# One transformer block on one core: q/k staging, v's last groups, w_out's low parts and the routing chain rearranged together

### Which function is being tuned?

```python
def reference(x, ...):                       # x: 1 x 1024 x 1024, float32
    hn = rms_norm(h, norm1_g)
    x_lru, g_lru, q, k, v = split(hn @ w_in) # 5 parts of 512 columns
    y_lru = rms_norm(rg_lru(conv(x_lru), ...) * gelu(g_lru), lru_out_g)
    q, k = rms_norm(q, q_norm_g), rms_norm(k, k_norm_g)   # 4 heads x 2 maps x 64
    o = diff_attention(q, k, v, lam, slopes) # softmax(map 0) - lam * softmax(map 1), times v
    y_att = rms_norm(o, sub_norm_g) * (1.0 - lambda_init)
    h = h + concat([y_lru, y_att]) @ w_out
    hn2 = rms_norm(h, norm2_g)
    # hier_moe: router logits from hn2, top-1 of 4 groups, top-2 of its 4 experts, gates by softmax
    for e in range(16):
        y += gate[:, e:e + 1] * ((silu(hn2 @ w_g[e]) * (hn2 @ w_u[e])) @ w_d[e])
    return h + y
```

### What was edited?

Six edits are made at once:

- q and k pass through three stage buffers instead of two, and v's last two weight units are split before the last two q/k normalizations on VectorE rather than behind them; on TensorE the last of q/k's small products goes behind `y_norm(2)` and `y_norm(3)`.
- v's groups 6 and 7 are computed inside attention's loop, ahead of the scores of items 1 and 2; their evacuations follow the exponentials of items 0 and 1. The weights buffer of attention (`pr`) and `w_out` get new places for that.
- All low parts of `w_out` are made by VectorE; GpSimd made six of the eight.
- TensorE transposes `h` itself, not the normalized rows: the norm's gain is multiplied into the router's weights once, its row scale is applied when the logits are read. The last block's residual is added in two halves.
- The first expert's first two low parts are made by VectorE right after the last logits product, before the logits are read; ScalarE starts the high parts earlier.
- In the lists, the gates are split into a high and a low part and summed by single-pass products; the token list is finished before the gates' operands; two copies go; the loads of the tile count move behind the first tile's transposes.

```diff
-    st_lo = at("st_lo", A1 + 10256, [P, 2, HALF])
-    st_hi = at("st_hi", A1 + 11280, [P, 2, HALF], F32R)
+    ST = 3
+    st_lo = at("st_lo", A1 + 9232, [P, ST, HALF])
+    st_hi = at("st_hi", A1 + 10768, [P, ST, HALF], F32R)
...
+        WOUT_LOW_AT = [t + 1 for t in WOUT_AT[:NM]] + [NI + 2, NI + 2]
...
# gpsimd
-            def wout_low(kk):
-                pool.wait_ge(wout_hi, kk + 1)
-                nc.gpsimd.tensor_tensor(wol[kk][:], wout[:, kk, :], woh[kk][:].bitcast(F32), ALU.subtract).then_inc(wout_lo, 1)
-                pool.wait_ge(wout_lo, kk + 1)
...
             gather()
-            pool.wait_ge(lists_ready, 2)
-            nt1 = pool.value_load(tiles_i[0:1, 1:2], min_val=NE - 1, max_val=MAX_TILES - 1)
...
             next_rows(2)
+            pool.wait_ge(lists_ready, 2)
+            nt1 = pool.value_load(tiles_i[0:1, 1:2], min_val=NE - 1, max_val=MAX_TILES - 1)
...
# scalar
+                        if j >= 4 * NM - 2 and j < 4 * NM:
+                            unit_high(j + 4)
...
+                if t < 2:
+                    v_out(NB - 2 + t)
                 if 0 <= t - 2 < NI:
                     t_out("w", t - 2)
...
             act.wait_ge(op_done, NB)
-            act.wait_ge(r_done, NB)
...
-            act.wait_ge(lists_ready, 2)
-            nt = act.value_load(tiles_i[0:1, 0:1], min_val=NE, max_val=MAX_TILES)
...
# vector
+                        if j == 4 * NM - 2:
+                            unit_low(4 * NM + 2)
+                            unit_low(4 * NM + 3)
                         dve.wait_ge(qk_rms, j + 1)
                         step(V.reciprocal(rt[:, j % 2, :], rt[:, j % 2, :]))
...
-                        if j >= 2:
-                            dve.wait_ge(qk_stored[j % 2], 32 * (j // 2))
+                        if j >= ST:
+                            dve.wait_ge(qk_stored[j % ST], 32 * (j // ST))
...
             for t in range(NI + 8):
+                for kk in range(NM + 2):
+                    if WOUT_LOW_AT[kk] == t:
+                        wout_low(kk)
...
+            V.tensor_tensor(wr[:], wr[:], g2c.unsqueeze(2).to_broadcast([P, KD, NR]), ALU.mult).then_inc(wr_scaled, 1)
...
+                        dve.wait_ge(op_half, 1)
+                        V.tensor_tensor(h[:, b % 2, 0:HALF], src[:, 0:HALF], xr[:, b % 2, 0:HALF], ALU.add).then_inc(h_half, 1)
+                        dve.wait_ge(op_done, NB)
+                        V.tensor_tensor(h[:, b % 2, HALF:D], src[:, HALF:D], xr[:, b % 2, HALF:D], ALU.add).then_inc(h_ready, 1)
...
                     dve.wait_ge(r_done, bb + 1)
-                    V.tensor_tensor(lg[:, bb, :], ps[:, 6 + bb % 2, 0:NR], br[:], ALU.add).then_inc(logits_ready, 1)
+                    if bb == NB - 1:
+                        for c in range(2):
+                            low(0, c, c + 1)
+                    V.scalar_tensor_tensor(out=lg[:, bb, :], in0=ps[:, 6 + bb % 2, 0:NR], scalar=rs[:, bb:bb + 1], in1=br[:],
+                                           op0=ALU.mult, op1=ALU.add).then_inc(logits_ready, 1)
...
-            step(V.tensor_copy(srow[:], srow_i[:]))
-            step(V.tensor_copy(scol[:], scol_i[:]))
...
-            for j in range(2):
-                V.tensor_tensor(lval[:, j, :, :], leq[:, j, :, :], gates[:, j, :].unsqueeze(2).to_broadcast(each),
-                                ALU.mult).then_inc(list_operands, 1)
             dve.wait_ge(list_mm, 1)
...
+            step(V.tensor_copy(gates_hi[:], gates[:]))
+            step(V.tensor_tensor(gates_lo[:], gates[:], gates_hi[:].bitcast(F32), ALU.subtract))
             for j in range(2):
+                for half, part in enumerate((gates_hi, gates_lo)):
+                    V.tensor_tensor(lval[:, j, :, half, :], leq[:, j, :, :], part[:, j, :].bitcast(F32).unsqueeze(2).to_broadcast(each),
+                                    ALU.mult).then_inc(list_operands, 1)
...
+            x_low(1)
             for j in range(3):
-                for c in range(NC):
+                for c in range(2 if j == 0 else 0, NC):
                     low(j, c, c + 1)
-                    if (j, c) == (0, 2):
-                        x_low(1)
...
# tensor
-            qk_norm(4 * NM - 1)
             y_norm(2)
             y_norm(3)
+            qk_norm(4 * NM - 1)
...
-            for b in range(NB):
+            for b in range(NB - 2):
+                v_group(b)
...
                 if t < NI:
+                    if t in (1, 2):
+                        v_group(NB - 3 + t)
...
-            def second_norm_transposed(b):
-                pe.wait_ge(hn2_ready, b + 1)
+            def h_transposed(b):
+                if b < NB - 1:
+                    pe.wait_ge(h_ready, b + 1)
+                else:
+                    pe.wait_ge(h_half, 1)
...
-            for n, (value, bank) in enumerate(((lfrm, 2), (lval, 3))):
-                for j in range(2):
-                    pe.wait_ge(list_operands, 2 * n + j + 1)
...
-            pe.wait_ge(lists_ready, 2)
-            nt = pe.value_load(tiles_i[0:1, 0:1], min_val=NE, max_val=MAX_TILES)
+            for j in range(2):
+                pe.wait_ge(list_operands, 2 * j + 4)
+                for b in range(NB):
+                    last = mm_(ps[:, 5, 0:64], lrow[:, j, b, :], lval[:, j, b, :, :].rearrange("p h n -> p (h n)"),
+                               start=(j == 0 and b == 0), stop=(j == 1 and b == NB - 1))
...
             rows_transposed()
+            pe.wait_ge(lists_ready, 2)
+            nt = pe.value_load(tiles_i[0:1, 0:1], min_val=NE, max_val=MAX_TILES)
```

More of the change, by code:

```diff
@@ L98, in build_block, with pr @@
     junk = at("junk", A3, [P, D])
-    pr = at("pr", A0 + 4096, [P, 3, 2, T])
+    prs = [at("pr0", A0 + 4096, [P, 2, T]), at("pr1", A2 + 4096, [P, 2, T]), at("pr2", A0 + 8192, [P, 2, T])]
+    pr_first = {0: at("pra", A3 + 1024, [P, 2, P]), 2: at("prb", A3 + 1280, [P, 2, 2 * P])}
+    def pr(t, cc, w0, w1=None):
+        lo, hi = (0, w0) if w1 is None else (w0, w1)
+        return pr_first.get(t, prs[t % 3])[:, cc, lo:hi]
     wT = at("wT", A0 + 10240, [P, 2, T])
@@ L105, in build_block, with wout @@
     yatt = at("yatt", A0, [P, NM, T])
-    wout = at("wout", A2 + 4096, [P, KD, D])
+    wout_a = at("wout_a", A0 + 6144, [P, 2, D])
+    wout_b = at("wout_b", A2 + 6144, [P, KD - 2, D])
+    def wout(kk):
+        return wout_a[:, kk, :] if kk < 2 else wout_b[:, kk - 2, :]
     woh = [at(f"woh{kk}", A1 + 4112 + D * kk, [P, D], F32R) for kk in range(KD)]
-    wol = [at(f"wol{kk}", A2 + 4096 + D * kk, [P, D], F32R) for kk in range(KD)]
+    wol = [at(f"wol{kk}", (A0 + 6144 if kk < 2 else A2 + 4096) + D * kk, [P, D], F32R) for kk in range(KD)]
     yh = [at(f"yh{gr}", A2 + 16384 + 2048 * gr, [P, 2, NM, P], F32R) for gr in range(2)]
@@ L116, in build_block @@
     h = at("h", A0 + 4096, [P, 2, D])
-    hn2 = at("hn2", A0 + 6144, [P, 2, D])
+    hn2 = at("hn2", A2 + 4096, [P, 2, D])
     hn2T = at("hn2T", A0 + 8192, [P, 2, KD, P])
@@ L148, in build_block @@
     gates = route("gates", [P, 2, NB])
+    gates_hi = route("gates_hi", [P, 2, NB], F32R)
+    gates_lo = route("gates_lo", [P, 2, NB], F32R)
     tfull = route("tfull", [P, NE, NB])
@@ L159, in build_block @@
     lfrm = at("lfrm", A0 + 2048, [P, 2, NB, 32], F32R)
-    lval = at("lval", A0 + 2560, [P, 2, NB, 32])
-    leq = at("leq", A0 + 3072, [P, 2, NB, 32])
+    lval = at("lval", A0 + 2560, [P, 2, NB, 2, 32], F32R)
+    leq = at("leq", A0 + 3584, [P, 2, NB, 32])
     NC = 4
@@ L195, in build_block @@
     vrow = at("vrow", A1 + 4112 + 6144, [P, P])
-    NV = 39
-    vc = const("vc", [P, 40])
+    NV = 47
+    vc = const("vc", [P, 48])
+    g2c = vc[:, 39:47]
     CW, CB, BA, BX, LAM, LG, QG, KG, SG = 0, 16, 20, 24, 28, 32, 36, 37, 38
@@ L277, in build_block @@
         qk_lo = sem("qk_lo")
-        qk_stored = [sem(f"qk_stored{i}") for i in range(2)]
+        qk_stored = [sem(f"qk_stored{i}") for i in range(ST)]
         heads_loaded = [sem(f"heads_loaded{i}") for i in range(2)]
@@ L300, in build_block @@
         op_done = sem("op_done")
+        op_half = sem("op_half")
+        h_half = sem("h_half")
+        wr_scaled = sem("wr_scaled")
         h_ready = sem("h_ready")
@@ L367, in x_bank, with v_bank @@
             return 2 * b if b < 4 else 4 + 2 * (b % 2)
+        def v_bank(b):
+            return b % 4 if b < NB - 2 else b
         def through(g):
@@ L408, in _ @@
             sp_.dma_start(vrow[SG:SG + 1, :], sub_norm_g).then_inc(vec_landed, 16)
+            sp_.dma_start(vrow[SG + 1:SG + 1 + KD, :], norm2_g[0].rearrange("(k c) -> k c", c=P)).then_inc(vec_landed, 16)
             for ap, row in ((q_norm_g, QG), (k_norm_g, KG)):
@@ L421, in load_head @@
             def load_head(hh):
-                for jj in (2 * NM + 2 * hh, 2 * NM + 2 * hh + 1):
-                    sp_.wait_ge(qk_stored[jj % 2], 32 * (jj // 2 + 1))
+                for jj in (2 * hh, 2 * hh + 1, 2 * NM + 2 * hh, 2 * NM + 2 * hh + 1):
```

(139 more changed lines are left out.)

30 lines of the change are left out of this document (13 added, 17 removed).

### Where does the old version spend its time?

How to read it: one execution, slowest core, us unless ns; L and a number is a source line. 1 busy time by engine, 2 the same in 40 slices (tenths; PEclk the granted TensorE clock), 3 DMA queues, 4 the chain that set the end, 5 groups by cost and what they waited for, 6 DMA issues and landing times.

```text
span 1021.0 us, 13348 instructions
## 1 busy us (share of the span) xinstructions
PE 933.4 (91%) x4415; PEld 760.9 (75%) x4416; DVE 656.8 (64%) x868; ACT 506.8 (50%) x741; POOL 149.7 (15%) x169
## 2 busy tenths in 40 slices
PE   5999999997999886999975899999999999999983
PEld 4877767774878876888865688888888888888872
DVE  6654448886718999432327667767676777778651
ACT  7356554343127787342224264646465656665530
POOL 1000000111200115400000111212231212122221
PEclk9999999999999999899985899999999999999996
DMA  8111112347638710342342698897979696969712
GB/s 255 50 42 42 42 41 83 124 140 196 156 93 234 146 30 1 123 153 105 115 167 105 213 291 294 283 333 260 343 231 370 213 374 196 375 205 378 240 41 42
DMA packets 91397, 181.87 MB, mean 178 GB/s; under 512 B 12861, under 2 KB 33378, under 8 KB 91362
## 3 DMA queue, kind: packets, MB, share of 16 engines
q1 hardware_dynamic: 81602, 146.80, 42.6%
q0 software_dynamic: 9760, 34.61, 13.4%
HBM read 150.98 MB, written 30.41 MB: 178 GB/s over the span
## 4 chain that ended last, share of the span: by engine, by line
PE 79%; DVE 8%; ACT 6%; issue 4%; DMA 2%; POOL 0%; SPq 0%; DVEq 0%; ACTq 0%; POOLq 0%
PE ps L1522 39%; PE ps L1295 14%; PE ps L1390 9%; PE ps L1376 4%; PE ps L1506 2%; DVE pr L1051 2%; ACT pr L786 2%; PE ps L1456 1%; PE ps L1420 1%; DVE rt L993 1%; PE ps L1407 1%; PE ps L1529 1%; DMA qk_rows<-st_lo 1%; PE ps L1432 1%; DMA xs_a<-in_x 1%
## 5 line engine op out<-in xcount | busy, mean ns | idle before, releaser
L1211 DVE TENSOR_TENSOR wlo<-raw,whi 128x1024 fp32r<-128x1024 f32 x192 | 225.0, 1220 | 49.2 <-ACT whi L830 27.9
L830 ACT ACTIVATE whi<-raw 128x1024 fp32r<-128x1024 f32 x192 | 197.7, 1058 | 79.3 <-PE ps L1522 74.3
L1522 PE MATMUL ps<-whi,xTh 128*128 128x512 f32 x384 | 153.9, 401 | 4.8 <-DVE xTl L1217 4.8
L1522 PE MATMUL ps<-whi,xTl 128*128 128x512 f32 x384 | 152.0, 396 | 0.0
L1522 PE MATMUL ps<-wlo,xTh 128*128 128x512 f32 x384 | 151.0, 393 | 0.0
L1295 PE MATMUL ps<-hnTh,wih 128*128 128x512 f32 x256 | 108.9, 425 | 0.0
L1295 PE MATMUL ps<-hnTl,wih 128*128 128x512 f32 x256 | 101.6, 397 | 0.0
L1295 PE MATMUL ps<-hnTh,wil 128*128 128x512 f32 x256 | 101.5, 396 | 0.0
L1522 PEld LDWEIGHTS ps<-whi,xTh 128*128 128x128 f32 x384 | 72.6, 189 | 20.4 <-DVE xTl L1217 2.8
L1522 PEld LDWEIGHTS ps<-whi,xTl 128*128 128x128 f32 x384 | 72.7, 189 | 16.4
L1522 PEld LDWEIGHTS ps<-wlo,xTh 128*128 128x128 f32 x384 | 72.8, 190 | 15.8
(11 more groups left out here) (261 smaller groups left out, 1647.6 us busy)
## 6 DMA issues: line engine op xcount, KB each, us to landing
raw<-in_w_expert_gate SPq DMA_DIRECT2D x64, 512.0 KB, 5.9
raw<-in_w_expert_up SPq DMA_DIRECT2D x64, 512.0 KB, 6.0
raw<-in_w_expert_down SPq DMA_DIRECT2D x64, 512.0 KB, 8.2
wraw<-in_w_in SPq DMA_DIRECT2D x20, 512.0 KB, 4.5
qk_rows<-st_hi POOLq DMA_DIRECT2D x16, 256.0 KB, 2.4
qk_rows<-st_lo POOLq DMA_DIRECT2D x16, 256.0 KB, 3.2
qs<-qk_rows SPq DMA_DIRECT2D x8, 512.0 KB, 7.8
kh<-qk_rows SPq DMA_DIRECT2D x8, 512.0 KB, 9.8
```

What stands on the lines that cost most here:

```text
L830: A(whi[NC * j + c][:].rearrange("p k n -> p (k n)"), raw[:, j, c, :], ACT.Copy).then_inc(hi_ready[j], 1)
L1211: V.tensor_tensor(wlo[NC * j + c][:].rearrange("p k n -> p (k n)"), raw[:, j, c, :], whi[NC * j + c][:].rearrange("p k n -> p (k n)").bitc ...
L1522: last = mm_(ps[:, bank, :], lhs[a][:, n, :], rhs, start=(n == 0 and a == 0 and w is whi), stop=(n == (KD, KD, KE)[j] - 1 and a == 1))
```

### How fast was the old version?

| what | value |
|---|---|
| median of three runs | 1022.98 us (1022.85 to 1024.27) |
| the profiled execution, its own time | 1022.8 us |
| its span | 1021.0 us |
| mean granted TensorE clock | 0.962 |
| busy: PE, DVE, ACT, POOL | 933.4, 656.8, 506.8, 149.7 us |
| chain that ended last, by engine | PE 79%, DVE 8%, ACT 6% |
| chain: expert products, line 1522 | 39% of the span |
| a low part of 128x1024 on DVE, line 1211, mean | 1220 ns |

### Faster or slower?

Faster: a run takes 1.7% less time than it did.

The changed kernel takes 1004.12 us (median of four runs, 1003.28 to 1006.99) against 1022.91 us before: a ratio of 0.9825, with a 95% interval of 0.9812 to 0.9838, or 18.8 us less. The profiled execution has a span of 1001.5 us, at a mean granted TensorE clock of 0.964.

What follows compares the result with a forecast made beforehand. TensorE was taken to set the end nearly everywhere, with gains only where it waits. The terms 7 (ahead of v) + 5 (attention's start) + 0 (`w_out`) + 5.5 (routing) gave 17.5 us less: 1005.5 us, range 997 to 1013.

Steps and rivals of the forecast that it cites:

- the one that it put first: Whole kernel: TensorE sets the end nearly everywhere; gains lie where it waits, ahead of v, at attention's edges, in routing.
- Ahead of v: Before v's first product: no store wait, splits ahead of two 3.4 us reciprocals; v starts near 248.5, minus 7 us.
- Attention's start: First attention items: their VectorE and ScalarE work runs under two of v's eight groups, minus 5 us.
- `w_out`'s low parts: Attention's end: 4 us back from slowed VectorE operations, against four new 1.22 us parts in the last head; counted as nothing.
- Routing up to the logits: Transposing h itself takes mean-square wait and scaling off the chain, about 4 us less; two low parts add 2.4 us.
- Routing, "minus 4" in the lists: Lists: 8.76 us of products lose their fp32 half; gather, transposes and first expert product stop waiting for all, minus 4.
- The expert loop: From 581 us on: an unbroken run of TensorE products that the change leaves alone.
- The feared other side: Attention: low parts overload VectorE, about 10 us, v's groups delay first scores 11 us; near 1026 us; chance of slower 0.04.

### Why was the prediction right, and where its terms were off?

The forecast was 1005.5 us, with a range of 997 to 1013; measured were 1004.12 us. The main cause is the one that it put first: TensorE waited at the seams between stages, and the change takes those waits away. Of the 19.5 us between the two profiled spans, 11.0 are waits of TensorE and 8.5 its busy time: the gates' products in the routing took 7.01 us and take 3.62, and others no longer run at a lowered clock behind a wait (eight small products ahead of v took 4.29 us and take 3.60). The largest share is ahead of v, 7.7 us. With two stage buffers and the late weight splits put back together the kernel took 1012.63 us, 8.5 us more.

- **Ahead of v, "minus 7 us", v "near 248.5".** Right: v's first product moved from 255.76 to 248.04 us. It takes both edits. With two stage buffers alone put back the kernel took 1009.28 us, with the late splits alone 1010.34 us; in each v started near 252 us. The third buffer takes away the wait for the store, the early splits the wait behind a reciprocal of 3.35 us, and while either is left, TensorE stands still and runs part of what follows at a lowered clock. In one detail the forecast misread the order: the splits did not stand behind the last two normalizations but between them (splits at 253.36, the last reciprocal at 255.63 us), so they moved ahead of one reciprocal more and not of two.
- **Attention's start, two of v's groups between the first items, "minus 5 us".** Right in sum, 5.2 us by the traces, and partly by luck. The reason that the forecast gave, the first two items' work running under v's groups, is worth 3.6 us, up to the sixth of attention's 32 items (a block of 128 queries in one head each); with v wholly ahead of attention again the kernel took 1006.79 us, 2.7 more. Another 1.6 us were gained up to the 26th item, where TensorE's clock differs: it fell to between 0.81 and 0.85 at 310 to 320 us in the kernel before and not in the changed one. The forecast has no such term, and no run isolates that dip; it came at other times with v ahead of attention (0.72) and with v in the loop and one of the two edits ahead of it undone (0.70 and 0.72), and not with both undone.
- **`w_out`'s low parts, all made by VectorE instead of six of eight by GpSimd, "I count nothing".** This step failed. The traces give 3.2 us; with four parts back on GpSimd the kernel took 1006.38 us, 2.3 more. The forecast set four parts of 1.22 us on VectorE against 4 us of slowed operations. But three operations ahead of `w_out` were slowed, by 5.2 us in all (1.94, 3.37 and 2.82 us where 1.02, 1.22 and 0.69 are usual), and two of the new parts (2.36 us from 393.37) stand where VectorE has to wait for TensorE next (2.63 us). The Trainium skill, in "SBUF — State Buffer", section "Who interferes with whom", says that a VectorE instruction with two SBUF inputs contends with a GpSimd instruction that reads SBUF. The trace agrees for GpSimd's subtractions, with the three durations above. It does not for GpSimd's scaling of the distances, which also reads SBUF: beside it, in the kernel before, VectorE's 128x1024 product of two SBUF tensors took its usual 1.22 us. The measurement decides: of these two only the subtraction held VectorE.
- **Routing up to the logits, "about 4 us" less and "plus 2.4 us".** Nearly right: 3.5 less and 2.4 more, together 1.1 us. Transposing the unnormalized rows, with the last residual in two halves (0.70 us on the chain instead of 1.24), shortened the way from the last residual to the end of the last logits products from 10.6 to 7.1 us, and the two low parts then cost their 2.4 us. The norm is not off the chain, though, as the forecast had it: the last logits products waited, by about 0.4 us, for an earlier block's logits that VectorE reads only after the last norm. With the two low parts behind the lists and each block's logits read one norm earlier the kernel took 1000.85 us, 3.3 less.
- **Routing, "minus 4" in the lists.** Too much: 2.8 us, with 0.4 of them ahead of the lists' products, where two copies went. The forecast counted the fp32 products that left (7.01 us of the 8.76) and did not ask what stood next: the gather. Before, it was issued at 552.82 us and took 4.2 us, so it landed near 557.0, only 2.6 us ahead of the transposes at 559.66. Now it takes 4.41 us, and the transposes wait for it.
- **The expert loop.** Right: from the first expert product to the end 457.0 us passed in both kernels.

So the sum fits better than its terms, as their errors partly cancel: 0.7 us too little ahead of v, 0.2 at attention's start and 3.2 at `w_out`, against 1.6 too much in the routing and 0.5 that the `w_out` stage itself lost. Of that last loss most lies in five runs of 36 products that take 8.34 us each instead of 8.27; its cause stays open. The feared other side, VectorE overfull in attention, did not come.

### What carries over to other kernels?

Where one engine bounds the whole, look at the seams between stages and list every wait that stands ahead of its next product: of two edits there, either alone left v almost 4 us late. A wait taken away is worth the distance to the next releaser, so look up when that one was ready (here the gather, 2.6 us earlier) before booking the length of what was removed. Work off the chain can still hold up what is on it (GpSimd's subtractions, by 5.2 us), and a filler put just ahead of the instruction that everybody waits for lands on the chain (2.4 us).

### What did the runs show of the hardware?

- In two runs a short gap cost TensorE more than itself. With two stage buffers put back TensorE stood still for 2.3 us shortly ahead of v; the granted clock was 0.60 of full between 248 and 256 us, and v's first six groups took 35.27 us instead of 33.13. With the late splits put back it stood still for 3.5 us, the clock was 0.87 between 254 and 262 us, and they took 34.84. In the routing of the changed kernel the granted clock is 0.50 from 512 to 548 us, so the first expert product's 48 matmuls take 13.62 us, where 11.06 is usual later. The Trainium skill, in "TensorE: Matmul & The Clock Gate", section "What's actually happening", has two states, 1.2 GHz after idling and 2.4 GHz when busy; the 0.50 agrees with the first, and 1.00 with the second.
- GpSimd's subtraction of two SBUF tensors held VectorE's operations with two SBUF inputs for 0.9 to 2.2 us each; its scaling of one tensor, 2.78 us long, held none.
